# A decoder layer whose conditioning stage computes in column tiles and hands its last quarter, split weights and two projections to the delta stage

## The edit

- The modulation matmuls work on 256 columns each, four column tiles of the array with `tile_position=(0, 32 * t)`; the four strips of a part land on partitions 0, 32, 64 and 96. The weights come in halves, in four buffers. Parts 2 to 5 are computed behind the last quarter of x, the last three of them behind the second projection.
- Alpha and beta are projected in plain float32 with four column tiles (two of the eight row blocks each), and a matmul with a picking matrix adds the strips and turns them.
- Quarters are taken in the order 3, 2, 1, 0. The last one, quarter 0, is not stored; its high part and remainder are made in place for the delta stage.
- The weights of heads 0 and 1 are loaded and split in conditioning, and the K and Q projections of item 0 are made there. The tiles `hm`, `w_raw`, `w_hi`, `w_lo`, the taps, the gate scalars and two PSUM banks outlive the stage. The gate scalars no longer go through HBM.
- The delta stage drops those loads, splits and projections; its semaphores are primed by SyncE and GpSimd, half each.
- In the expert stage GpSimd's down remainders no longer wait for VectorE's last up remainder.

```diff
+STRIPS = 4
+CW = D // STRIPS
+HALF = KT // 2
+ADA = 4
+ORDER = (3, 2, 1, 0)
+class Handed:
...
+        self.conv_all = sb("conv_all", [P, H, 3, TAPS])
+        self.scal_all = sb("scal_all", [P, ITEMS, NSC, QT])
+        self.w_raw = [sb(f"w_raw{i}", [P, PK, 4, P]) for i in range(2)]
...
+        self.hm = sb("hm", [P, 2, 2, KT, QW], F32R)
...
 @block.sync (conditioning)
+            def load_w(n):
+                i, j = divmod(n, SPLIT_PIECES)
+                if n >= 2:
+                    sp.wait_ge(w_hi_made[n % 2], n // 2)
+                    sp.wait_ge(w_lo_made[n % 2], n // 2)
+                for s in range(4):
+                    sp.dma_start(w_raw[n % 2][:, :, s, :], ...).then_inc(w_loaded[n % 2], 16)
+            for n in range(ADA):
+                load_ada(n)
...
+            for r in range(NQ):
+                if r == NQ - 1:
+                    load_w(0)
+                    load_w(1)
+                sp.dma_start(x_tok[r][:], x_v[ORDER[r]]).then_inc(x_loaded[r], 16)
+            load_w(2)
+            load_w(3)
+            load_ada(4)
+            load_ada(5)
+            load_w(4)
+            load_w(5)
+            load_ada(6)
+            load_w(6)
+            load_w(7)
+            for n in range(7, 12):
+                load_ada(n)
...
 @block.gpsimd (conditioning)
+            for n in range(SPLIT_PIECES):
+                split_low(n)
+            pool.wait_ge(ab_t_done, NQ)
+            for k in range(KT):
+                pool.wait_ge(hm_hi, k + 1)
+                nc.gpsimd.tensor_tensor(hm[:, 0, 1, k, :], raw_hm[1][:, k, :], hm[:, 0, 0, k, :].bitcast(F32),
+                                        ALU.subtract).then_inc(hm_lo, 1)
+            for n in range(SPLIT_PIECES, 2 * SPLIT_PIECES):
+                split_low(n)
...
 @block.scalar (conditioning)
+            with nc.allow_non_contiguous_dma(reason="one value on each partition"):
+                for s in range(3):
+                    for j in range(TAPS):
+                        act.dma_start(conv_all[:, :, s, j], ...).then_inc(conv_loaded, 16)
...
 @block.tensor (conditioning)
+            def part(j):
+                if j >= 2:
+                    pe.wait_ge(part_added, j - 1)
+                for b in range(2):
+                    n = 2 * j + b
+                    pe.wait_ge(ada_loaded[n % ADA], 16 * (n // ADA + 1))
+                    for i in range(HALF):
+                        k = b * HALF + i
+                        for t in range(STRIPS):
+                            last = nc.tensor.matmul(p_mod[j % 2][32 * t:32 * t + 1, 0:CW], cond[:, k:k + 1],
+                                                    ada[n % ADA][:, i, t * CW:(t + 1) * CW],
+                                                    start=(k == 0), stop=(k == KT - 1), tile_position=(0, 32 * t))
+                    last.then_inc(half_done, 1)
...
+            turn(0)
+            for r in range(1, NQ):
+                turn(r)
+                alpha_beta(r - 1)
+                gather_strips(r - 1)
+            alpha_beta(NQ - 1)
+            gather_strips(NQ - 1)
+            project(K_SLOT)
...
+            part(2)
...
+            project(Q_SLOT)
+            for j in range(3, 6):
+                part(j)
...
 deltanet_phase
-            load_weights(0, 0, 0, 2)
-            sp.dma_start(hm_f[:, 0, 1], hm_rows[0]).then_inc(hm_loaded, 16)
-            load_weights(0, 0, 2)
-            sp.dma_start(scal_all[:].rearrange("p i s t -> p (i s t)"), gate_scalars).then_inc(setup_loaded, 16)
...
-            load_weights(1, 1)
...
-            for j in range(SPLIT_PIECES):
-                split_low(0, 0, j)
...
-            split_low(1, 1, 0)
-            split_low(1, 1, 1)
...
-            project(0, 0, 0, 3 * 4 * KT)
+            project(0, 0, 3 * 2 * KT, 3 * 4 * KT)
...
 expert_phase
             def split_down(e, u):
-                pool.wait_ge(lo_made[UP_KT - 1], made(e))
                 for i in DOWN_PAIRS:
```

More of the change, by code:

```diff
@@ L48, in allocators, with __init__ @@
     return sb, ps, sem
-def conditioning_phase(nc, c, x, ada_w, ada_b, w_in, a_log, dt_bias, mod_rows, hm_rows, gate_scalars, cum_rows):
+STRIPS = 4
[3 more added lines that the diff above has]
+ORDER = (3, 2, 1, 0)
+PRIME = 2
+SPLIT_PIECES = 4
+PK = KT // SPLIT_PIECES
+K_SLOT, Q_SLOT, V_SLOT, Z_SLOT = range(4)
+W_IN_PART = (1, 0, 2, 3)
+class Handed:
+    def __init__(self, nc, ctx):
+        sb = lambda name, shape, dtype=F32: ctx.enter_context(nc.sbuf_tensor(f"handed_{name}", shape, dtype))
+        self.conv_all = sb("conv_all", [P, H, 3, TAPS])
+        self.scal_all = sb("scal_all", [P, ITEMS, NSC, QT])
+        self.w_raw = [sb(f"w_raw{i}", [P, PK, 4, P]) for i in range(2)]
+        with ExitStack() as first:
+            early = lambda name, shape: first.enter_context(nc.sbuf_tensor(f"first_{name}", shape, F32))
+            self.raw_hm = [early(f"raw_hm{i}", [P, KT, QW]) for i in range(2)]
+            self.ada = [early(f"ada{i}", [P, HALF, D]) for i in range(2)]
+            self.x_tok = [early(f"x_tok{i}", [P, QT, D]) for i in range(NQ)]
+        self.hm = sb("hm", [P, 2, 2, KT, QW], F32R)
+        self.w_hi, self.w_lo = [], []
+        for i in range(2):
+            self.w_hi.append(sb(f"w_hi{i}", [P, KT, 4, P], F32R))
+            self.w_lo.append(sb(f"w_lo{i}", [P, KT, 4, P], F32R))
+        self.pa = [ctx.enter_context(nc.psum_tensor(f"handed_pa{i}", [P, QW], F32)) for i in range(2)]
@@ L68, in conditioning_phase @@
[L68 removed]
         ident = sb("ident", [P, P])
[L70 removed]
+        pick = sb("pick", [P, 2 * H])
+        ab_t = sb("ab_t", [P, QW])
         ab = sb("ab", [P, NT, 2 * H])
@@ L85, in conditioning_phase @@
         p_tot = ps("p_tot", [P, QW])
[L87 to L91, removed]
+        cleared, gate_step, pick_ready = sem("cleared"), sem("gate_step"), sem("pick_ready")
+        c_loaded, bias_loaded, rows_loaded, wab_loaded, conv_loaded, mod_stored = (
+            sem(n) for n in "c_loaded bias_loaded rows_loaded wab_loaded conv_loaded mod_stored".split())
@@ L92, in conditioning_phase @@
+        ada_loaded = [sem(f"ada_loaded{i}") for i in range(ADA)]
+        half_done = sem("half_done")
+        x_loaded = [sem(f"x_loaded{i}") for i in range(NQ)]
+        hm_stored = [[sem(f"hm_stored{r}_{b}") for b in range(2)] for r in range(NQ - 1)]
+        w_loaded = [sem("w_loaded0"), sem("w_loaded1")]
+        w_hi_made, w_lo_made = [sem("w_hi_made0"), sem("w_hi_made1")], [sem("w_lo_made0"), sem("w_lo_made1")]
         cum_lined, cum_turned, cum_kept, cum_stored = (sem(n) for n in "cum_lined cum_turned cum_kept cum_stored".split())
@@ L99, in conditioning_phase @@
-        w_in_v = w_in.rearrange("(k p) n -> p k n", p=P)
+        (cond_ready, cond_tanh_ready, ident_ready, part_added, part_fixed, x_transposed, x_mod, hm_hi, hm_lo,
+         ab_done, ab_saved, chain, chain_act, cum_done, const_ready, projected) = (
+            sem(n) for n in ("cond_ready cond_tanh_ready ident_ready part_added part_fixed x_transposed x_mod "
+                             "hm_hi hm_lo ab_done ab_saved chain chain_act cum_done "
+                             "const_ready projected").split())
@@ L114, in _, with load_ada @@
[L114 to L131, removed]
+            def load_ada(n):
+                j, b = divmod(n, 2)
+                if n >= ADA:
+                    sp.wait_ge(half_done, n - ADA + 1)
+                sp.dma_start(ada[n % ADA][:], ada_v[:, b * HALF:(b + 1) * HALF, j * D:(j + 1) * D]).then_inc(ada_loaded[n % ADA], 16)
@@ L135, in _ @@
[L135 to L138, removed]
+            for t in range(STRIPS):
+                sp.dma_start(mod_rows.rearrange("a (j t n) -> a j t n", j=6, t=STRIPS)[:, :, t], mod[32 * t:32 * t + 1]).then_inc(mod_stored, 16)
+            sp.wait_ge(conv_loaded, 16 * 3 * TAPS)
@@ L139, in _ @@
             sp.wait_ge(cum_stored, 16)
[L140 to L143, removed]
+            for r in range(NQ - 1):
+                for b in range(2):
+                    sp.wait_ge(hm_stored[r][b], 16)
+            sp.wait_ge(mod_stored, 16 * STRIPS)
         @block.gpsimd
@@ L156, in _ @@
                                     pattern=[[1, P]], channel_multiplier=-1).then_inc(const_ready, 1)
[L158 to L219, removed]
@@ new lines, in split_low @@
+            def split_low(n):
+                i, j = divmod(n, SPLIT_PIECES)
+                part = slice(j * PK, (j + 1) * PK)
+                if j == 0:
+                    pool.wait_ge(x_transposed, KT * (2 * i + 2))
+                pool.wait_ge(w_hi_made[n % 2], n // 2 + 1)
+                nc.gpsimd.tensor_tensor(w_lo[i][:, part].rearrange("p k c n -> p (k c n)"),
+                                        w_raw[n % 2][:].rearrange("p k c n -> p (k c n)"),
+                                        w_hi[i][:, part].bitcast(F32).rearrange("p k c n -> p (k c n)"),
+                                        ALU.subtract).then_inc(w_lo_made[n % 2], 1)
@@ new lines, in modulate @@
```

(153 more changed lines are left out.)

197 lines of the change are left out of this document (86 added, 111 removed).

## The program it belongs to

```python
cond = silu(c)
mod = cond @ ada_w + ada_b                       # 1024 x 6144, six parts: sh1, sc1, gt1, sh2, sc2, gt2
hm = x * (1.0 + sc1) + sh1                       # 2048 x 1024
p = hm @ w_in                                    # q, k, v, z (1024 columns each), a and b (8 each)
qkv = silu(causal_dwconv(qkv, conv_w))
beta = sigmoid(b)
g = -exp(a_log) * softplus(a + dt_bias)
o = chunk_gated_delta_rule(q, k, v, g, beta)     # 8 heads of 128
...
y = moe(h)                                       # 32 experts: (silu(x @ w_gate) * (x @ w_up)) @ w_down
```

## Where the time went without the edit

| | before |
|---|---|
| time, median of 3 (lowest to highest) | 3147.69 us (3146.43 to 3149.13) |
| profiled execution: its own time, its span | 3147.16 us, 3145.5 us |
| PE (TensorE) busy | 2718.0 us, 86% |
| DVE (VectorE) busy | 1950.3 us, 62% |
| ACT (ScalarE) busy | 1136.8 us, 36% |
| POOL (GpSimd) busy | 914.4 us, 29% |
| HBM traffic over the span | 177 GB/s |

### One profiled run, no edit

How to read it: one execution, slowest core, us unless ns; L and a number is a source line. 1 busy time by engine, 2 the same in 40 slices (tenths; PEclk the granted TensorE clock), 3 DMA queues, 4 the chain that set the end, 5 groups by cost and what they waited for, 6 DMA issues and landing times. The chain is left out here.

```text
span 3145.5 us, 49904 instructions
## 1 busy us (share of the span) xinstructions
PE 2718.0 (86%) x15325; PEld 2271.7 (72%) x15326; DVE 1950.3 (62%) x3438; ACT 1136.8 (36%) x2072; POOL 914.4 (29%) x866
## 2 busy tenths in 40 slices
PE   7937999999999999999999699819999999999900
PEld 2326888888888888888888588618888888888700
DVE  1426777666666666766766587765447664555447
ACT  0223343333332332333332211116447664556312
POOL 0024333111110110111111155515235544444357
PEclk9978999999999999999999799859999999999955
DMA  8544434431332322313321344339568887887766
GB/s 331 205 98 177 158 110 152 171 141 71 119 121 92 119 99 87 118 65 121 118 75 57 109 141 154 123 120 366 193 246 320 334 331 283 291 309 273 274 234 213
DMA packets 223336, 559.96 MB, mean 178 GB/s; under 512 B 32038, under 2 KB 81318, under 8 KB 213414
## 3 DMA queue, kind: packets, MB, share of 16 engines
q1 hardware_dynamic: 201832, 479.98, 42.0%
q0 software_dynamic: 11808, 43.00, 4.1%
q10 hardware_dynamic: 9504, 34.61, 2.7%
HBM read 446.65 MB, written 110.88 MB: 177 GB/s over the span
## 5 line engine op out<-in xcount | busy, mean ns | idle before, releaser
L1115 PE MATMUL delta_pa<-delta_hm,delta_w_hi 128*128 (+1 forms) x2048 | 771.1, 421 | 64.7 <-POOL delta_w_lo L660 34.4
L1115 PEld LDWEIGHTS delta_pa<-delta_hm,delta_w_hi 128*128 128x128 f32 x2048 | 377.8, 191 | 116.6 <-issue 65.7
L1115 PE MATMUL delta_pa<-delta_hm,delta_w_lo 128*128 (+1 forms) x1024 | 411.7, 402 | 0.0
L1941 POOL TENSOR_TENSOR expert_down_lo<-expert_raw,expert_down_hi 128x1024 fp32r<-128x1024 f32 x128 | 303.1, 2403 | 242.6 <-DVE expert_up_lo L2034 233.7
L2034 DVE TENSOR_TENSOR expert_up_lo<-expert_raw,expert_up_hi 128x1024 fp32r<-128x1024 f32 x256 | 315.8, 1303 | 13.8 <-ACT expert_up_hi L1977 12.9
L795 ACT ACTIVATE delta_inv_t<-delta_b 128x256 f32<-128x256 f32 x384 | 147.7, 385 | 487.0 <-PE delta_b L1183 429.9
L1977 ACT CAST expert_up_hi<-expert_raw 128x1024 fp32r<-128x1024 f32 x256 | 246.8, 1063 | 52.7 <-DMA expert_raw<-in_w_up 52.7
L1140 PE MATMUL delta_b<-delta_inv,delta_lower 128*128 128x128 f32 x1536 | 238.9, 278 | 16.9 <-DVE delta_v_beta L961 15.6
L1140 PEld LDWEIGHTS delta_b<-delta_inv,delta_lower 128*128 128x128 f32 x1536 | 214.7, 192 | 42.9 <-DVE delta_inv L926 27.6
L889 DVE SCALAR_TENSOR_TENSOR delta_conv_acc<-delta_conv_in,delta_conv_w_item,delta_conv_acc 128x512 f32<-128x512 f32 x288 | 225.5, 783 | 2.5
L699 POOL TENSOR_TENSOR delta_o_s<-delta_o_s,delta_o_sum 128x4 f32<-128x4 f32 x32 | 16.0, 501 | 707.9 <-DVE delta_o_sum L1069 707.9
(11 more groups left out here) (328 smaller groups left out, 5830.3 us busy)
## 6 DMA issues: line engine op xcount, KB each, us to landing
expert_raw<-in_w_gate SPq DMA_DIRECT2D x128, 512.0 KB, 6.9
expert_raw<-in_w_up SPq DMA_DIRECT2D x128, 512.0 KB, 8.3
expert_raw<-in_w_down SPq DMA_DIRECT2D x64, 1024.0 KB, 7.6
delta_w_hi<-w_split SPq DMA_DIRECT2D x24, 2048.0 KB, 8.7
delta_w_lo<-w_split SPq DMA_DIRECT2D x24, 2048.0 KB, 14.0
y_rows<-expert_y_out ACTq DMA_DIRECT2D x50, 512.0 KB, 6.9
cond_ada<-in_ada_w SPq DMA_DIRECT2D x6, 4096.0 KB, 13.9
delta_w_raw<-in_w_in SPq DMA_DIRECT2D x128, 128.0 KB, 2.9
```

The lines of the kernel that those rows point to most:

```text
L1115: last = nc.tensor.matmul(pa[c % 2][:], w[par][:, k, c, :], x, start=(k == 0 and part == 0), stop=(k == KT - 1 and part == 2))
L1941: nc.gpsimd.tensor_tensor(lo, raw[i][:, j, :], hi.bitcast(F32), ALU.subtract).then_inc(lo_made[i], 1)
```

## Expected

The prediction took the kernel's opening to be bound by chains, not TensorE's throughput. From 3147.7 us it took 46 for the delta stage's opening and 38 for conditioning, expert stage 0, giving 3064 us, range 3042 to 3102.

## On the chip

The kernel now needs 2.2% less time.

The changed kernel takes 3076.74 us (median of 4, 3075.74 to 3077.52) against 3147.06 us before (3143.25 to 3149.13, measured beside it): a ratio of 0.9778, 95% interval 0.9761 to 0.9795, 70 us less. The forecast was 3064 us.

The account below looks back on a forecast made before the run.

Parts of the forecast that it names:

- The opening was to gain 46 us: Delta stage's start: masks no longer behind weight splits, exponents some 24 us into the stage instead of 70, 46 us.
- The projections of K and Q were to be inside conditioning: Conditioning: the stage ends near 138 instead of 176 us with both projections inside.
- those of V and Z, about 11 us: Delta stage's opening: these projections, about 11 us, fit inside the time until the exponents start.
- Conditioning was to end 38 us earlier: Conditioning: loads set the pace, so the stage ends near 138 instead of 176, 38 us earlier.
- 44 MB of loads: Conditioning: 25 MB modulation weights, 8 x, 4 projection weights, 6 stores; 120 us at 369 GB/s.
- 10 us of the DMA queues: Conditioning: about 10 us added to the loads' 120 us for twelve scattered loads of taps.
- A part was to cost 4 to 5 us in strips: Conditioning: a modulation part on four column strips side by side takes 4 to 5 us instead of 13.89.
- With the strips one after another: Conditioning, alternative case: parts still cost 14 us, the stage ends near 175, kernel about 3100 us; no separate chance.
- The expert stage was to gain 0 us: Expert stage: releasing GpSimd earlier shortens nothing TensorE waits for, 0 us.
- The way to slower: Expert stage: overlapping remainders slow, TensorE waits 4 us more per expert; with serial strips 3230 us; slower 0.03.

## Afterwards

### Why the prediction was right in direction and 13 us short

The forecast was 3064 us within 3042 to 3102; measured were 3076.7 us. Main cause of the outcome: work and loads left the line ahead of the delta stage's first item. From the stage's first instruction to the first matmul with the recurrent state it took 109 us before and 60.3 after, 48.7 of the 70 us; conditioning gave 17.2, the expert stage 5.

- The opening was to gain 46 us because the masks would no longer stand behind the weight splits, and the exponents would start 24 us into the stage instead of 70. They start at 24.7 (the masks at 8.0, where about 8 us of constants and priming were put), and the gain is 48.7 us. Another 4.1 us came from the four exponents themselves, 2.07 us instead of 6.15 beside GpSimd's remainders. The masks alone are not enough: moved to the front in the old kernel they brought the exponents 19 us earlier and the whole kernel 7.8 us, since ScalarE made the squares of K at 245.4 us all the same, behind the loads of head 1's weights and of the second quarter. The change takes away both lines. With head 1's loads and splits alone put back, 16 us of the opening return, 12.2 because the masks start behind two remainders again and 4.1 in slower exponents. The rest, head 0's weights, the first quarter and their splits, was not taken apart further.
- The projections of K and Q were to be inside conditioning and those of V and Z, about 11 us, to fit in the opening. They fit; but with K and Q moved back the kernel takes 3080.8 us, within the scatter. A projection that runs beside the 16.65 us of masks cost nothing in either stage that could be measured.
- Conditioning was to end 38 us earlier, near 138, set by 44 MB of loads. This is the step that failed: it ended 17.2 us earlier, at 159.3. The stage hung on a chain that starts with the first modulation, and that stood still: ScalarE issued twelve loads of 4 KB in 4-byte pieces for 49.93 us, 20.9 us past the time when its columns were ready. I had charged those loads 10 us of the DMA queues (10.21 us is what SyncE took to issue them in the kernel before, while 82 GB/s moved) and nothing to the engine that issues them. With the loads issued by SyncE behind those of x, the stage ended at 137.7 us, 21.5 us earlier, and the kernel took 3060.2 us.
- That 137.7 meets the 138 of the forecast is luck in part. The last weights had landed at 127.9 us by then, and 10 us more went to the last half of a part, its sum and the stores behind it, which had no term in the sum. Luck also made the total look better: conditioning fell 21 us short, and the opening and the expert stage gained 8 more than they were given.
- VectorE's rounding of the last quarter's tiles took 1478 ns in the median (2572 at most) against 420 before, 11.47 us for eight, while GpSimd made remainders beside it, and the copy of alpha and beta stood behind them. The Trainium skill's GPSIMD Engine Reference, 8. Key points, says that GpSimd shares its SBUF interfaces with VectorE, with contention for instructions in a two-port mode or with two SBUF inputs; the trace fits that. It did not set the stage's end: with the loads of taps moved, the eight roundings took 4.91 us, other VectorE instructions were slow in their place, and from the first modulation to the sum of the last part both kernels took 98.6 us.
- A part was to cost 4 to 5 us in strips; it costs 3.8 at a granted clock of 1.00. The Trainium skill's TensorE: Matmul & The Clock Gate, section Why this matters for your kernels, states 2.38 times for three column tiles with M = 32 and N = 512. Here, with M = 1 and N = 256, four tiles side by side against the same four in turn give 4.49 / 1.91 = 2.35 times for a half, and 13.89 / 3.82 = 3.6 times for a part against the kernel before. What the strips' standing side by side brings the kernel, a few microseconds (7.4 with the order undone, 3.6 of it in the stage), is far less than the 55 us by which TensorE's busy time in conditioning fell. With the strips one after another the forecast had about 3100 us; with the order undone, where some overlap is left, it was 3084.2.
- The expert stage was to gain 0 us. It gained 5: with GpSimd again made to wait for VectorE's last up remainder the kernel took 6.9 us more, and TensorE's waits for up remainders rose from 2.2 us in 3 times to 6.2 in 8. The row of waits was there to be read before; I took it as too small to matter. The way to slower, that down and up remainders slow each other, did not cost VectorE anything, 1307 ns in the mean against 1303, and GpSimd 206 ns in the mean, which TensorE did not wait for.

### What to carry to other kernels

Before a chain is shortened, list everything that ends near the wait being removed: here the masks and ScalarE's line of loads ended within 2 us of each other, and moving the masks alone gave 7.8 us of the 20 it promised. Before a stage is timed by its first instruction, see which engine has it: work that is not counted, here the priming of semaphores, can stand ahead of it. A DMA costs the engine that issues it too: here loads of many tiny pieces belonged on an engine whose next work nobody waited for, and behind the bulk loads. TensorE time saved ahead of a load or beside a mask is not kernel time; ask what the last instruction of the stage waited for.

### What the runs showed of the hardware that I had not expected

- The time to issue the same twelve loads of 4-byte pieces went with what else was moving: 10.21 us on SyncE while 82 GB/s moved (kernel before), 23.95 us on SyncE at 280 GB/s (loads of taps moved), 49.93 us on ScalarE at 352 GB/s (changed kernel). The last differs in the engine too, so its share is not shown.
- With neighbours in program order on different column tiles, 32 matmul instructions of 256 columns took 1.91 us; with neighbours on the same tile 4.49 us, at the same granted clock of 1.00.
- VectorE's rounding copy of 128x512 slowed from 420 to 1478 ns in the median beside GpSimd's subtractions, eight of its two-input subtractions took 9.23 us beside them (old kernel with the masks first) against 4.91 us (old kernel), and four exponents of 128x128 took 6.15 us beside them against 1.11. In the expert stage, once GpSimd no longer waited for VectorE's last up remainder, VectorE's subtractions stayed at 1307 ns in the mean against 1303.
